# Deferring each feature's filter on VectorE until the next feature's bank is emptied

### What does this kernel compute?

```python
h = _rms_norm(x, p['ln_mix_pre'])
... = jnp.split(h @ p['w_in'], _split_points(), axis=-1)
xx = jnp.concatenate([conv_hist, qkv_raw], axis=1)
conv = sum(xx[:, i:i + L] * conv_w[i] for i in range(CONV_W))   # CONV_W = 4
qkv = jax.nn.silu(conv)
q, k, v = jnp.split(qkv, ...)
k = _l2norm(k.reshape(Bsz, L, B_HEADS, B_DK))
```

### What was edited?

VectorE keeps a list of at most one feature that has been emptied and not yet filtered. At each kv step it empties the bank first, then filters the feature in the list, then puts the new one in it (f < 6). The wait for SiLU goes from the emptying to the filter. At f = 5 the copy of the three history columns is split: features 0 to 4 at once, feature 5 after its filter. In the last window feature 5 is filtered in its own step. In the list of steps ("conv", j, 0) stands behind ("kv", j, 7); for windows 2 and 3 this puts it behind a "prep" as well.

```diff
-    s += kv(0, 2) + [("sq", 1)] + kv(0, 6, 3) + [("conv", 0, 0)] + kv(0, 7) + [("norm", 1), ("ba", 1), ("xs", 1)] + kv(0, 4)
+    s += kv(0, 2) + [("sq", 1)] + kv(0, 6, 3) + kv(0, 7) + [("conv", 0, 0), ("norm", 1), ("ba", 1), ("xs", 1)] + kv(0, 4)
...
-    s += kv(1, 1, 2) + [("norm", 3), ("sq", 2)] + kv(1, 6, 3) + [("conv", 1, 0)] + kv(1, 7) + [("norm", 2), ("ba", 3)]
+    s += kv(1, 1, 2) + [("norm", 3), ("sq", 2)] + kv(1, 6, 3) + kv(1, 7) + [("conv", 1, 0), ("norm", 2), ("ba", 3)]
...
-        s += (kv(j, 6) if j == 2 else kv(j, 0, 1, 2) + [("prep", 2 * j - 2)] + kv(j, 6, 3)) + [("conv", j, 0)]
-        s += ([("prep", 2 * j - 2)] if j == 2 else [("prep", 2 * j - 1)]) + kv(j, 7, 4) + [("kn", 2 * j)] + kv(j, 5)
+        s += kv(j, 6) if j == 2 else kv(j, 0, 1, 2) + [("prep", 2 * j - 2)] + kv(j, 6, 3)
+        s += ([("prep", 2 * j - 2)] if j == 2 else [("prep", 2 * j - 1)]) + kv(j, 7) + [("conv", j, 0)] + kv(j, 4) + [("kn", 2 * j)] + kv(j, 5)
...
+        evicted = []
+        def convolve(j, f):
+            if j > 0 and f in (0, 4):
+                wait("silu", 2 * j - (f == 0))
+            dve.wait_ge(*unit_out(("kv", j, f)))
+            w = lambda tap: convw[:, 4 + f, tap:tap + 1]
+            own(TS(ykv[:, f], raw[:, f, 0:2 * P], w(0), None, ALU.mult))
+            for tap in range(1, 4):
+                op = STT(out=ykv[:, f], in0=raw[:, f, tap:tap + 2 * P], scalar=w(tap), in1=ykv[:, f], op0=ALU.mult, op1=ALU.add)
+                own(op) if tap < 3 else to(op, "convk")
+            if f == 5 and j < NJ - 1:
+                wait("convk", 6 * j + 6)
+                own(dve.tensor_copy(raw[:, 5, 0:3], raw[:, 5, 2 * P:]))
...
-                    else:
-                        wait("silu", 2 * j - 1)
-                if f == 4 and j > 0:
-                    wait("silu", 2 * j)
...
                 to(op, unit_out(step)[0])
+                if evicted:
+                    convolve(*evicted.pop())
                 if f < 6:
-                    (the same wait and four operations, in place)
+                    evicted.append((j, f))
                 if f == 5 and j < NJ - 1:
-                    wait("convk", 6 * j + 6)
-                    own(dve.tensor_copy(raw[:, 0:6, 0:3], raw[:, 0:6, 2 * P:]))
+                    wait("convk", 6 * j + 5)
+                    own(dve.tensor_copy(raw[:, 0:5, 0:3], raw[:, 0:5, 2 * P:]))
+                elif f == 5:
+                    convolve(*evicted.pop())
```

### Where does the old version spend its time?

One profiled execution on the slowest core, in us unless ns is written; L12 is line 12 of the kernel. 1 busy time (PEld: TensorE's weight loads), 2 busy tenths in 40 slices (PEclk: granted clock), 3 DMA queues, 4 the chain that ended last, 5 costly groups with the idle time before them and its releaser, 6 DMA issues.

```text
span 586.9 us, 9603 instructions; the slowest of 8 cores (581.7 to 586.9 us)
## 1 busy us (share of the span) xinstructions
PE 511.9 (87%) x3969; PEld 475.7 (81%) x3969; DVE 289.5 (49%) x482; ACT 177.7 (30%) x326; POOL 178.6 (30%) x186
## 2 busy tenths in 40 slices
PE   0859679889999995798899999999996999999970
PEld 0758568789999994446889999998996999999960
DVE  1895997896952899484313355552214111110001
ACT  3715425265367430527324212112012100000100
POOL 1447356269682685021002313100312000000002
PEclk9979978899999998599789999999998999999996
DMA  8950000000338673045235221214994888889998
GB/s 212 316 150 1 1 1 2 0 1 1 109 114 285 219 240 112 0 134 171 90 108 180 73 73 37 73 37 168 311 285 141 288 296 292 295 283 281 297 95 149
DMA packets 29459, 86.92 MB, mean 148 GB/s; under 512 B 4676, under 2 KB 9688, under 8 KB 28776
## 3 DMA queue, kind: packets, MB, share of 16 engines
q1 hardware_dynamic: 29272, 86.25, 48.1%
q10 hardware_dynamic: 144, 0.05, 0.1%
HBM read 83.94 MB, written 2.42 MB: 147 GB/s over the span
## 4 chain that ended last, share of the span: by engine, by line
PE 64%; DVE 19%; ACT 6%; DMA 5%; issue 3%; SPq 1%; POOL 0%; POOLq 0%; DVEq 0%; ACTq 0%
PE psum L465 35%; PE psum L470 12%; PE psum L544 7%; DVE z L1312 6%; PE psum L597 3%; DVE tmp L1373 3%; DMA kvw<-in_kvw 2%; DMA ring<-in_wp 2%; DVE tmp L1372 2%; DVE ssb L1264 2%; ACT big L909 2%; ACT z L909 1%; DVE x_lo L371 1%; ACT L907 1%; DVE z L1310 1%
## 5 line engine op out<-in xcount | busy, mean ns | idle before, releaser
L465 PE MATMUL psum<-hlast,ring 128*128 128x132 f32 (+2 forms) x672 | 87.2, 288 | 0.0
L465 PEld LDWEIGHTS psum<-hlast,ring 128*128 128x128 f32 x672 | 83.2, 196 | 2.8 <-issue 1.8
L465 PE MATMUL psum<-vb,ring 128*128 128x132 f32 x704 | 81.2, 279 | 3.9 <-DVE vb L360 3.9
L465 PEld LDWEIGHTS psum<-vb,ring 128*128 128x128 f32 x704 | 80.9, 193 | 4.1 <-DVE vb L360 4.1
L1312 DVE SCALAR_TENSOR_TENSOR z<-raws,vec,z 128x256 f32<-128x256 f32 x72 | 61.1, 848 | 2.6
L907 ACT ACT_TABLE_LOAD x26 | 33.4, 1283 | 61.7 <-DVE z L1312 43.0
L1783 POOL TENSOR_TENSOR kT<-kT,vec 128x396 f32<-128x396 f32 (+1 forms) x6 | 4.6, 773 | 136.7 <-ACT big L909 120.6
L465 PE MATMUL psum<-at,ring 128*128 128x132 f32 x352 | 40.6, 277 | 3.9 <-DMA ring<-in_wp 3.9
L465 PEld LDWEIGHTS psum<-at,ring 128*128 128x128 f32 x352 | 39.9, 190 | 4.4 <-DMA ring<-in_wp 4.4
L544 PE MATMUL psum<-x_lo,w_hi 128*128 128x256 f32 (+1 forms) x280 | 42.3, 298 | 0.6 <-DVE x_lo L371 0.6
L1628 DVE TENSOR_TENSOR big<-psum,rb 128x264 f32<-128x264 f32 x22 | 9.5, 433 | 63.9 <-PE psum L465 61.8
(11 more groups left out here) (355 smaller groups left out, 892.5 us busy)
## 6 DMA issues: line engine op xcount, KB each, us to landing
ring<-in_wp SPq DMA_DIRECT2D x130, 512.0 KB, 4.7
kvw<-in_kvw SPq DMA_DIRECT2D x4, 1024.0 KB, 15.4
ring<-in_wp SPq DMA_DIRECT2D x8, 384.0 KB, 5.3
hpre<-in_xw SPq DMA_DIRECT2D x2, 1024.0 KB, 18.2
hlast<-in_xw SPq DMA_DIRECT2D x1, 1040.0 KB, 25.8
hpre<-in_xw SPq DMA_DIRECT2D x2, 512.0 KB, 8.9
hpre<-in_memT SPq DMA_DIRECT2D x1, 1024.0 KB, 7.8
hpre<-in_xown SPq DMA_DIRECT2D x1, 528.0 KB, 4.3
```

Source lines behind the costliest of these rows:

```text
L465: mm = pe.matmul(out, ring[:, a % RING, P * b:P * b + P], rhs(k0 + i), start=(k0 + i == 0), stop=(k0 + i == last - 1))
```

### What were the times without the change?

| | before |
|---|---|
| time, median of 3 runs | 589.16 us (587.77 to 589.81) |
| the profiled execution | span 586.9 us, on core 6, the slowest of 8 (581.7 to 586.9) |
| granted TensorE clock, die 0 / die 1 | 0.941 / 0.944 |
| busy, whole span: PE / VectorE / ScalarE / GpSimd | 511.9 / 289.5 / 177.7 / 178.6 us |
| 60 to 80 us: PE / VectorE / ScalarE / GpSimd busy | 15.48 / 19.43 / 8.87 / 7.89 us of 20 |
| 80 to 100 us: the same | 15.48 / 18.34 / 5.07 / 12.09 us of 20 |
| 140 to 160 us: the same | 20.00 / 19.29 / 9.36 / 14.63 us of 20 |
| PE psum L544 (the kv matmuls), share of the chain over 20 to 230 us | 18.9% |
| VectorE z L1312 (the filter's last three taps), the same | 15.5% |

### What was predicted before the run?

VectorE was taken to bound the kv stage up to about 113 us, with TensorE back to back from there. The terms -1.5 + 0.8 + 0.2 summed to -0.5 us, so 588.7 us, range 585.0 to 592.0 us.

### Did it help?

The edit cost 1.2% of the run time.

| | before | after |
|---|---|---|
| time, median | 588.83 us (587.77 to 589.81, 4 runs) | 596.73 us (593.27 to 598.5, 4 runs) |
| ratio of after to before | | 1.012, 95% interval 1.008 to 1.0159: slower by 1.2% |
| spans of the 8 cores in the profiled execution | 581.7 to 586.9 us | 589.2 to 591.0 us (its time 593.27 us) |
| granted TensorE clock, die 0 / die 1 | 0.941 / 0.944 | 0.946 / 0.942 |
| busy (profiles of cores 6 and 2): PE / VectorE / ScalarE / GpSimd | 511.9 / 289.5 / 177.7 / 178.6 us | 508.8 / 282.7 / 180.9 / 174.6 us |

The two medians here differ by 7.9 us, and the ratio makes 7.1 us (0.012 x 588.8); the text goes by the ratio.

A forecast was written before the change was run, and what follows sets the result against it.

The forecast's parts named there:

- A TensorE that is ahead gives it nothing: sum 0: Low weights passing feature 0's filter: TensorE's 6.7 us wait should nearly vanish, but VectorE is the bound, so 0 gained.
- Hardly a gap: VectorE in the kv stage up to about 113 us: said to have hardly a gap, with TensorE waiting for it.
- 1.5 us saved: Feature 0's filter meets less slowing: a third of the 4.4 us by which its last three taps exceed the others.
- 0.8 us lost: Conv steps of windows 0 and 1: feature 3's filter comes one emptying (0.41 us) later, twice 0.4 us lost.
- The split copy: The split copy costs 0.2 us a window, half of it exposed: 0.2 us lost in the sum.
- the prediction's three terms: Up to the decay parameters: 1.5 us saved on slowing, 0.8 us lost on the convs, 0.2 us on the copy.
- The filter of feature 4 leaves the idle time, the filter of feature 5 leaves the path in exchange: 0: Window 1: feature 4's filter leaves idle time ahead of ("xs", 2), feature 5's the path ahead of ("par", 0): 0.
- again 0: The same shift of one filter reaches TensorE's wait of 2.0 us for vb: no gain or loss, 0.
- back to back: From about 113 us on, TensorE was said to run back to back, no longer waiting for VectorE.
- The way to slower: ("conv", 2, 0), ("conv", 3, 0) behind a "prep": late keys' norms, 2 us each, about 592.5 us; slower by over 0.3%: 0.27.

### Why was the prediction wrong?

It forecast 588.7 us, no clear change, with a range of 585.0 to 592.0 us; the time was 596.73 us, by the ratio 7.1 us more than before. Below, gg stands for the decay parameters, which TensorE needs at about 110 us, vb for VectorE's scaled values in "prep", and "the first panel" for TensorE's first matmul of the projection behind the kv stage.

**The main cause.** In window 3 the filter of feature 3 is deferred until the bank of feature 7 is emptied. TensorE is the bound there and finishes feature 7 some 4.3 us after the bank of feature 3 is empty (164.7 against 160.4 us), so the filter ends at 168.2 us instead of 163.4. The SiLU and the squares of the keys come after it, and TensorE waits 4.0 us for them. The granted clock then falls to a mean of 0.66 from 170 to 175 us, between the levels of 1.2 and 2.4 GHz, and the matmuls up to the first panel take 6.28 instead of 4.59 us. With this one filter put back in its own step, the changed kernel took 588.68 us beside 589.86 for the kernel before (ratio 1.0008, 0.9968 to 1.0047). With this one filter deferred in the kernel before, and ScalarE's list of that window in the new order, it took 601.12 us beside 590.2 (ratio 1.0138, 1.0077 to 1.0198). The new order of the list in windows 2 and 3, without any deferred filter, gave a ratio of 1.0006.

**"A TensorE that is ahead gives it nothing: sum 0" (the low weights come earlier).** Right in kind. TensorE's wait for the low weights fell from 6.7 to 2.2 us, its waits for the sums of squares grew from 5.5 to 11.5 us, and VectorE still set the pace up to gg. "Hardly a gap" was too strong for VectorE: the prediction's own rows have it idle for 5.13 us ahead of the norm of window 1.

**"1.5 us saved" by less slowing of the filter of feature 0.** Missed in place, near in size by luck. VectorE was held there about as long: 5.08 us in an instruction of the weights that takes 0.68 us otherwise, and 4.94 us in the filter's last three taps. The gain came in window 1, where the three taps of one filter took 9.20 us before, meeting two GpSimd multiplies, and 5.99 us after, meeting one; from the norm of window 1 to that of window 2 VectorE took 42.5 us instead of 44.4.

**"0.8 us lost" as the SiLU of windows 0 and 1 comes one emptying later, 0.4 us each.** In window 0 the norm of window 1 came 32.7 us behind the first one, against 31.8, so 0.9 us later for a term of 0.4. In window 1 the gain above covers it. The split copy took 0.17 and 0.17 us where the one copy took 0.18, so 0.2 us a window as said; half of that in three windows would be 0.3 us, and the sum had 0.2.

All this together is the stretch from VectorE's first norm product to gg: 87.2 us before and 85.9 after, 1.3 us gained, where the prediction's three terms together have 0.5.

**"The filter of feature 4 leaves the idle time, the filter of feature 5 leaves the path in exchange: 0" (window 1).** Right up to gg, and the longest wait for vb stayed at 2.0 us. VectorE stood idle for 4.38 us ahead of the norm of window 2, against 0.68 before, and was one filter behind from there on.

**The step that failed is that the sum ended at the wait for vb.** The prediction said of the shift of one filter "again 0" and had no term for windows 2 and 3, where the deferred filter must wait for TensorE itself. Before, ScalarE's squares were ready at 166.5 us and wanted at 167.9 us, 1.4 us to spare, and one unit of TensorE takes 2.9 us. These rows were in the trace of before; the prediction read VectorE up to 113 us and called the rest back to back. In place of 0 the runs showed 4.0 us of waiting and 1.7 us of slower matmuls behind it.

**The way to slower, the SiLU of windows 2 and 3 behind a "prep" on ScalarE and 2 us lost in each, priced at 592.5 us** (588.7 and twice 2 make 592.7, which the range up to 592.0 left out). The place was right: the keys' norm reaches TensorE late. Its cause was wrong: the new order of ScalarE's list alone gave a ratio of 1.0006 (0.9984 to 1.0028), and ScalarE stood idle for 5.62 us ahead of the late SiLU. Its count was wrong: window 2 has no such wait, since there the squares were ready 7.2 us early before the change (130.7 for 137.9 us). Its size was wrong: 4.0 us and 1.7 us of lower clock behind it in window 3, against 2 us.

**What is left of the 6.1 us** by which the stretch from VectorE's first norm product to its rope step behind the kv stage grew. From gg to the first panel it took 61.3 us before and 68.7 after. Putting feature 3 of window 3 back in its own step takes 5.7 us off (to 63.0), and putting feature 5 of window 2 back too takes 0.2 us more (62.8). That second filter had delayed the SiLU of the values, for which TensorE waited 0.9 to 1.5 us; with it back, five of the eight cores waited 0.8 or 0.9 us for the squares of the keys instead. The rest there, 1.5 us (62.8 against 61.3), is as large as the gain ahead of gg. The new list order has part of it: with the order alone it took 5.23 us from the norm's sum to the first panel against 4.59, and the whole stretch was 1.1 us longer, which the times don't settle.

### What carries over to other kernels?

Deferring work behind the next input's arrival gained here where the deferring engine, VectorE, was the one behind (1.3 us up to the decay parameters), and lost where the producer, TensorE, was the bound. There the deferred work waits for one more unit of the producer, so compare that unit (2.9 us here, 4.3 us with the "prep" between) with the spare time of whoever needs the work (1.4 us), unit by unit and at the last ones above all.

A pipeline that is one item behind has to catch up somewhere, so look for a place where the engine is idle. The filter of feature 3 in its own step cost next to nothing in window 3 (ratio 1.0008). The same step in window 2 too, where two filters then ran ahead of a result for which TensorE already waited, made that wait 4.4 instead of 2.0 us and the ratio 1.0059.

### What did the runs show of the hardware?

In these rows an instruction of VectorE with two operands in SBUF stood still for as long as a large GpSimd instruction ran beside it, whichever instruction it was. Before (core 6), an operation of the filter, here from the chain of waits, and after (core 4), 512 columns of the low weights, which take 0.68 us otherwise, each ended 0.3 to 0.6 us after GpSimd's. VectorE's and GpSimd's row of before, then of after:

```profile
27.74 4.89 DVE z L1312
```

```profile
27.75 4.60 POOL L1676 TENSOR_TENSOR w_lo<-kvw,w_hi 128x2048 fp32r<-128x2048 f32 x1 [1.24 <-ACT w_hi L909]
```

```profile
26.83 5.08 DVE L1298 TENSOR_TENSOR w_lo<-kvw,w_hi7a 128x512 fp32r<-128x512 f32 x1
```

```profile
26.65 4.71 POOL L1687 TENSOR_TENSOR w_lo<-kvw,w_hi 128x2048 fp32r<-128x2048 f32 x1 [0.83 <-ACT w_hi L909]
...
82.54 3.79 POOL L1682 TENSOR_TENSOR hpre<-hpre,vec 128x2048 f32<-128x2048 f32 x1
```

VectorE's sum of squares, with one operand in SBUF, ran beside the last of these and took no longer for it (3.70 us, against 3.79 alone in the kernel before, at 87.39 us):

```profile
82.79 3.70 DVE L1280 TENSOR_REDUCE ssb<-at 128x256 f32<-128x2048 f32 x1
```

By the Trainium skill, page "SBUF — State Buffer", section "Who interferes with whom", a VectorE instruction with two SBUF inputs and a GpSimd instruction that reads SBUF exclude each other for a whole instruction, and `tensor_reduce` on trn2 does not contend; by that rule, these rows agree. One tensor in SBUF was not always enough to go free: the filter's first operation, a TENSOR_SCALAR that otherwise takes 0.35 us, took 1.97 us in the kernel before (from 24.69 us), until GpSimd's multiply of 21.71 to 26.51 us had ended. So the change moved the stall from the filter to the weights and saved nothing at that place.

ScalarE's change of table took 1.28 us, and its next activation began 1.30 us after the load began. In the kernel before (core 6):

```profile
166.46 1.12 ACT L909 ACTIVATE z<-psum,gc 128x128 f32<-128x128 f32 x4
167.60 1.28 ACT L907 ACT_TABLE_LOAD   x1
168.90 0.63 ACT L909 ACTIVATE z<-z 128x512 f32<-128x512 f32 x1
```

The Trainium skill, page "ScalarE: Activation LUTs", section "What ACT_TABLE_LOAD costs", has about 1283 ns for the load, which agrees, and about 1380 ns more for a drain. These rows show no such drain: the activation ended at 167.58 us (166.46 + 1.12), the load followed at 167.60 and the next activation at 168.90 us. The measurement decides here.
